# Prompt attention: one copy of turned weights in four moved from ScalarE to VectorE

**Profile.** The page is one execution under the profiler, slowest core; times in us unless marked ns, Lnnn a source line. Parts: engine busy times, 40 slices in busy tenths (PEclk is TensorE's granted clock), DMA queues, the critical chain, the costliest instruction groups (busy, mean ns, idle before and its releaser), DMA issues. The chain is left out here.

```text
span 3054.1 us, 44855 instructions
## 1 busy us (share of the span) xinstructions
PE 2766.3 (91%) x15387; PEld 2218.3 (73%) x15387; DVE 1732.5 (57%) x2290; ACT 909.1 (30%) x1701; POOL 563.7 (18%) x779
## 2 busy tenths in 40 slices
PE   6777899999999989998879789988989999999997
PEld 4456556656656667875544789964989999999997
DVE  7559988989889876217734362563262222222226
ACT  4221111111211214009932541321053333333234
POOL 1010132232232100000033000041003333222223
PEclk8788899999999999999979799999999999999999
DMA  9866799998899841202179431144111111111111
GB/s 356 329 217 189 232 335 313 335 323 300 311 344 323 276 124 35 59 21 78 29 231 325 141 122 35 35 166 145 35 49 42 42 41 41 55 41 45 44 41 56
DMA packets 338067, 478.20 MB, mean 157 GB/s; under 512 B 26454, under 2 KB 215251, under 8 KB 336060
## 3 DMA queue, kind: packets, MB, share of 16 engines
q1 hardware_dynamic: 300036, 349.81, 34.5%
q0 software_dynamic: 37296, 125.54, 11.6%
q10 hardware_dynamic: 552, 0.57, 0.1%
HBM read 453.21 MB, written 22.62 MB: 156 GB/s over the span
## 5 line engine op out<-in xcount | busy, mean ns | idle before, releaser
L88 DVE TENSOR_TENSOR wlo<-raw,whi 128x1024 fp32r<-128x1024 f32 (+1 forms) x184 | 221.0, 1211 | 393.3 <-ACT whi L84 393.3
L111 PE MATMUL banks<-ffn_ghi,whi 128*128 128x344 f32 (+1 forms) x880 | 324.3, 369 | 71.5 <-DVE ffn_glo L1623 40.2
L1831 POOL TENSOR_TENSOR xT<-xT,ffn_down 128x344 f32<-128x344 f32 x264 | 249.0, 945 | 713.6 <-ACT ffn_down L1875 709.2
L84 ACT ACTIVATE whi<-raw 128x1024 fp32r<-128x1024 f32 (+1 forms) x184 | 189.1, 1040 | 588.9 <-PE banks L113 471.8
L111 PE MATMUL banks<-ffn_hhi,whi 128*128 128x344 f32 x1056 | 339.3, 321 | 7.9 <-DVE ffn_hlo L141 5.1
L112 PE MATMUL banks<-ffn_hlo,whi 128*128 128x344 f32 x1056 | 338.0, 320 | 0.0
L113 PE MATMUL banks<-ffn_hhi,wlo 128*128 128x344 f32 x1056 | 338.0, 320 | 0.0
L621 DVE TENSOR_TENSOR ffn_kt<-ffn_kt,ffn_q 128x1024 f32<-128x1024 f32 x256 | 311.6, 1217 | 39.5 <-DMA ffn_kt<-in_cache_k_dram 39.5
L608 POOL DMA_DIRECT2D ffn_vt<-in_cache_v_dram x384 | 206.0, 537 | 651.6 <-issue 637.6
L113 PE MATMUL banks<-ffn_ghi,wlo 128*128 128x344 f32 (+1 forms) x880 | 316.2, 359 | 0.0
L112 PE MATMUL banks<-ffn_glo,whi 128*128 128x344 f32 (+1 forms) x880 | 316.0, 359 | 0.0
(11 more groups left out here) (455 smaller groups left out, 4825.2 us busy)
## 6 DMA issues: line engine op xcount, KB each, us to landing
ffn_kt<-in_cache_k_dram SPq DMA_DIRECT2D x512, 256.0 KB, 4.4
ffn_vt<-in_cache_v_dram POOLq DMA_DIRECT2D x384, 256.0 KB, 5.1
raw<-in_w_ffn_gate_dram SPq DMA_DIRECT2D x44, 512.0 KB, 3.9
raw<-in_w_ffn_up_dram SPq DMA_DIRECT2D x44, 512.0 KB, 4.2
raw<-in_w_ffn_down_dram SPq DMA_DIRECT2D x44, 512.0 KB, 4.7
s_vt<-in_cache_v_dram POOLq DMA_DIRECT2D x64, 256.0 KB, 5.6
s_vt<-in_cache_v_dram SPq DMA_DIRECT2D x64, 256.0 KB, 6.4
a_wide<-in_w_ffn_gate_dram SPq DMA_DIRECT2D x11, 1024.0 KB, 9.9
```

The lines of the kernel that those rows point to most:

```text
L84: act.activation(self.k.whi[c % W_RING][:, 0:self.width], self.slots[s][:, 0:self.width], ACT.Copy).then_inc(self.hi_done, 1)
L88: dve.tensor_tensor(self.k.wlo[c % W_RING][:, 0:self.width], self.slots[self.slot(n, c)][:, 0:self.width], self.k.whi[c % W_RING][:, 0:sel ...
L111: pe.matmul(out, whi, rhi, start=first, stop=False)
L1831: pool.tensor_tensor(x, x, dt_[:, m % DR, 0:n], ALU.add).then_inc(added, 1)
```

**Timings so far.**

| what | number |
|---|---|
| median of three runs | 3057.19 us |
| the profiled execution, its own time / its span | 3055.68 us / 3054.1 us |
| granted TensorE clock, mean | 0.952 |
| busy share of the span: PE, DVE, ACT, POOL | 91%, 57%, 30%, 18% |
| attention, 1376 to 1540 us: PE, DVE, ACT busy | 138.80, 125.33, 144.97 us |
| of these, 1482 to 1500 us (18 us): PE, DVE, ACT busy | 16.45, 14.46, 15.93 us |

**Computes.**

```python
def sb_weights(z, q_pos, k_pos):
    mask = k_pos[None, :] < q_pos[:, None]
    log_keep = jnp.where(mask, jax.nn.log_sigmoid(-z), 0.0)
    after = lax.cumsum(log_keep, axis=z.ndim - 1, reverse=True) - log_keep
    return jnp.where(mask, jnp.exp(jax.nn.log_sigmoid(z) + after), 0.0)
...
        z = jnp.einsum('bqhd,bkhd->bhqk', q_blk, k).astype(F32) * scale + bias_f
        w = sb_weights(z, q_p, k_pos)
        return jnp.einsum('bhqk,bkhd->bqhd', w.astype(v.dtype), v)
```

**Change tried.** The second head's second piece of each step that has two goes from PSUM to `wT` by VectorE. ScalarE leaves it out. VectorE makes the copy of step s - 2 after the scans of step s and before its products. TensorE's waits for copies are split over two semaphores, one for each engine.

```diff
--- before.py
+++ after.py
@@ -2075,6 +2075,16 @@
         of_chunk = lambda s, c: [("turn", s, h, c) for h in range(2)]
         of_step = lambda s: [item for c in range(len(chunks(s))) for item in of_chunk(s, c)]
 
+        by_dve = lambda item: item[0] == "turn" and item[2] == 1 and item[3] == 1
+        taken_dve = self.sem("at_taken_dve")
+
+        def turns_taken(pe, upto):
+
+            turns = [x for x in items[:upto] if x[0] == "turn"]
+            on_dve = sum(by_dve(x) for x in turns)
+            pe.wait_ge(S["taken"], len(turns) - on_dve)
+            if on_dve:
+                pe.wait_ge(taken_dve, on_dve)
         with nc.Block() as block:
             @block.sync
             def _(sp):
@@ -2121,6 +2131,8 @@
                                        bias=bias[:, 2 * j + h:2 * j + h + 1], scale=0.125).then_inc(S["chance"], 1)
 
                 def take(item):
+                    if by_dve(item):
+                        return
                     n = number[item]
                     act.wait_ge(S["turned"], n + 1)
                     if item[0] == "rows":
@@ -2161,18 +2173,33 @@
             @block.vector
             def _(v):
                 v.wait_ge(S["edges"], 1)
-                for s in range(STEPS):
-                    t, n = s % SLOTS, chunks(s)[-1][1]
-                    m = first_chunk[s + 1]
-                    for h in range(2):
-                        v.wait_ge(S["kept"], 2 * m - 1 + h)
-                        back = keep[:, t, h, NP - 1:(NP - n - 1 if n < NP else None):-1]
-                        v.tensor_tensor_scan(back, back, back, 1.0, ALU.mult, ALU.min).then_inc(S["scanned"], 1)
-                    for h in range(2):
-                        v.wait_ge(S["chance"], 2 * m - 1 + h)
-                        v.wait_ge(S["scanned"], 2 * s + h + 1)
-                        v.tensor_tensor(w[:, t, h, 0:n], w[:, t, h, 0:n], keep[:, t, h, NP - n + 1:NP + 1],
-                                        ALU.mult).then_inc(S["weighted"], 1)
+                def take(item):
+                    _, s, h, c = item
+                    n0, n1 = chunks(s)[c]
+                    n = number[item]
+                    v.wait_ge(S["turned"], n + 1)
+                    if s >= 2:
+                        v.wait_ge(S["pv"], s - 1)
+                    v.tensor_copy(wT[:, s % 2, h, n0:n1], ps[4 + n % 2][:, 0:n1 - n0]).then_inc(taken_dve, 1)
+
+                for s in range(STEPS + 2):
+                    if s < STEPS:
+                        t, n = s % SLOTS, chunks(s)[-1][1]
+                        m = first_chunk[s + 1]
+                        for h in range(2):
+                            v.wait_ge(S["kept"], 2 * m - 1 + h)
+                            back = keep[:, t, h, NP - 1:(NP - n - 1 if n < NP else None):-1]
+                            v.tensor_tensor_scan(back, back, back, 1.0, ALU.mult, ALU.min).then_inc(S["scanned"], 1)
+                    if s >= 2:
+                        for item in of_step(s - 2):
+                            if by_dve(item):
+                                take(item)
+                    if s < STEPS:
+                        for h in range(2):
+                            v.wait_ge(S["chance"], 2 * m - 1 + h)
+                            v.wait_ge(S["scanned"], 2 * s + h + 1)
+                            v.tensor_tensor(w[:, t, h, 0:n], w[:, t, h, 0:n], keep[:, t, h, NP - n + 1:NP + 1],
+                                            ALU.mult).then_inc(S["weighted"], 1)
 
             @block.tensor
             def _(pe):
@@ -2200,7 +2227,7 @@
                         if before[0] == "rows":
                             pe.wait_ge(S["v_rows" if before[2] else "k_rows"], before[1] * 2 + before[3] + 1)
                         else:
-                            pe.wait_ge(S["taken"], sum(x[0] == "turn" for x in items[:n - 1]))
+                            turns_taken(pe, n - 1)
                     if item[0] == "rows":
                         _, j, which, half = item
                         for b in range(4):
@@ -2221,7 +2248,7 @@
                         pe.wait_ge(S["v_rows"], 2 * j + 2)
                     if j and qb % 4 == 0:
                         pe.wait_ge(S["out_sb"], 2 * (j - 1) + qb // 4 + 1)
-                    pe.wait_ge(S["taken"], sum(x[0] == "turn" for x in items[:number[of_step(s)[-1]] + 1]))
+                    turns_taken(pe, number[of_step(s)[-1]] + 1)
                     for kb in range(qb + 1):
                         for h in range(2):
                             i = pe.matmul(ps[6 + qb // 4][h * 64:h * 64 + 64, qb % 4 * P:(qb % 4 + 1) * P],
```

**Outcome.** Change in run time: +0.47%.

The changed kernel takes 3068.16 us (median; 3052.88 to 3080.13), the kernel before 3053.69 us over the runs beside it. The ratio is 1.0047, with a 95% interval of 1.0031 to 1.0062: slower by about 14 us, between 9 and 19 us. The profiled execution of the changed kernel has a span of 3061.7 us.

A forecast was written before the change was run, and what follows sets the result against it. ScalarE was taken to set the pace (busy 145 of 164 us). Per pair, 1.8 us freed against 2 to 2.5 us of waiting gave 0 to +0.7 us, about +2 us in all: 3058 us, range 3046 to 3069 us.

The forecast's parts named there:

- The cause of the loss: At each pair's end, the 256-column copy behind VectorE's 1024-column scans frees TensorE's second bank late; TensorE, then ScalarE, wait 2 to 2.5 us.
- The other three sizes of copy: On VectorE, 384- and 512-column copies run at once, freeing ScalarE; the 128-column copy comes about when its bank is next wanted.
- a microsecond off ScalarE is worth up to a microsecond: Around the change ScalarE sets the pace; time freed there shortens the stage by up to its length, if VectorE's slack fits.
- The sum: Per head pair, a wait of 2 to 2.5 us against 1.8 us freed on ScalarE: net 0 to +0.7 us.
- The price of a copy on VectorE: Each moved copy was expected to take much the same on VectorE as on ScalarE, 0.317 to 0.599 us by size.
- The way to the other side: Scores already made hide the delay at the pair's end; the whole 7.1 us comes out, about 3050 us; no separate chance given.

**Why the prediction had the direction and the range right, and the size of the loss wrong.**

The time was put at 3058 us within 3046 to 3069 us, with a change of about +2 us; it came out at 3068.16 us, and the change is 0.47% (0.31% to 0.62%), 14 us. That it would be within 1% held. The size of the change did not: it was seven times the forecast. That the time fell inside the range, with 0.8 us to spare, is luck more than reckoning. The range was as wide as the spread of single runs, and it was built on a median of three runs of the kernel before (3057.19 us) that lies 3.5 us above the median of the 22 (3053.69 us).

**The cause of the loss, foreseen.** The prediction said that the 256-column piece is copied behind the 1024-column scans, that TensorE's second bank comes free late at each pair's end, and that TensorE and then ScalarE wait 2 to 2.5 us. This is what the trace shows: TensorE stands for 2.25 us until VectorE has made the copy at 1417.09, and the attention grows from 167.2 to 179.5 us. The other three sizes of copy went as foreseen, but for one place: VectorE makes the 384 and 512 copies at once, and no wait follows the 128 ones. The exception is the last pair, behind which no short scans come. There the 384 copy lies behind the 1024-column products and TensorE waits 0.84 to 0.93 us for it, once, in the two variants without the late 256 copy that come next. The main cause is also shown by experiment. With only those four copies moved the attention took 180.0 us; with the other twelve moved and these left with ScalarE, 167.2 us; with all sixteen moved, but this one put before the scans instead of after them, 167.1 us. The main cause is the place of four copies in VectorE's order, not the move to VectorE.

**The step that failed most: that a microsecond off ScalarE is worth up to a microsecond.** The sum set 1.8 us a pair of freed ScalarE time against the wait, 7.1 us in all. It was worth nothing. With all 16 copies off ScalarE and no late bank, the attention took 167.1 us against 167.2 us, and the time from one pair's 1024-column scans to the next's was 39.16 us, 39.15 us before. The time freed was also smaller than the sum's. It added up the durations of the copies, but copies in a row overlap: two of 512 columns take 1.09 us and one 0.60 us. Over these 39.16 us ScalarE's busy time fell by 1.4 us, from 35.90 to 34.51 us. The reading rested on ScalarE's busy time, 145 of 164 us, and on VectorE's waits for ScalarE. Both are true of the stage as a whole, but the busy time of each stretch says something else. In the kernel before, behind a pair's end, just where the 384- and 512-column copies come:

```profile
1413.85:1420.70 6.85, 6.85 (x63) 5.05 (x62) 4.65 (x10) 5.63 (x15) 0.00 (x0) 1.00 0.52 144
1453.00:1459.80 6.80, 6.80 (x62) 5.00 (x61) 4.65 (x10) 5.64 (x15) 0.00 (x0) 1.00 0.49 142
```

TensorE (the first number behind the length) is busy for all of the 6.85 us, ScalarE for 5.63. The turned long pieces and the products with the values of the long steps fall on the next pair's short steps, and TensorE is full. With all 16 copies on VectorE and no late bank the same stretch is:

```profile
1414.40:1421.20 6.80, 6.80 (x62) 4.99 (x61) 4.78 (x9) 5.15 (x14) 0.00 (x0) 1.00 0.51 144
```

ScalarE has 0.48 us less to do and TensorE as much as before, and the stretch is 0.05 us shorter. In the long steps the two engines wait for each other, and time freed on one comes back as a wait. That was read from the rows at one place only. A 128-column copy is taken away there, which frees 0.16 us (two such copies in a row take 0.48 us, one 0.31 us). Two lines of ScalarE's timeline show the same block of copies right after it, before:

```profile
1407.10 1.09 ACT L2141 ACTIVATE at_wT<-banks 128x512 f32<-128x512 f32 x2 [0.55 <-PE banks L2214]
```

and after:

```profile
1411.00 1.09 ACT L2153 ACTIVATE at_wT<-banks 128x512 f32<-128x512 f32 x2 [0.71 <-PE banks L2241]
```

The wait for TensorE grew from 0.55 to 0.71 us, by just those 0.16 us.

**The term that was left out: the granted clock behind the wait.** The wait itself was sized right, at 2.25 us, but each pair became longer by 3.2 to 3.4 us (from one pair's 1024-column scans to the next: 39.15 us before; 42.3, 42.5 and 42.5 us after). Behind the wait TensorE's granted clock is 0.61 over 4.4 us (0.66 and 0.67 behind the next two), a mix of its two levels, 2.4 and 1.2 GHz, and this in a stretch where TensorE is busy for 4.1 of 4.4 us. With 16 transposes of no use put into the wait, the clock stayed at 1.00 and a pair took 41.5 us: 2.4 us for the wait, about 0.9 us for the clock. The Trainium skill says, in "TensorE: Matmul & The Clock Gate", in its part on the HAM clock gate, that the gate is set by how busy the array has been recently; the fall from 1.00 to 0.61 right after 2.25 us of no work, and its absence with work put in, agree.

**The price of a copy on VectorE** was taken as ScalarE's, and nearly held: 692 ns to 599 ns at 512 columns, 264 ns to 317 ns at 128. The Trainium skill has, in "VectorE: DVE Perf Modes", in the section on why PSUM operands drop a tier, that VectorE reads fp32 from PSUM at its plain rate; the trace agrees, as the 512-column copy from PSUM (692 ns) is no faster than the product of two SBUF operands of that size (676 ns).

**The sum again.** Four ends of a pair, with 2.4 us of wait and about 0.9 us of clock each, less nothing for freed time: about 13 us. The traces show 12.3 us over the whole attention, or 12.9 us counted from the first long scans. The measured 14 us, with its interval of 9 to 19 us, agrees. The way to the other side, that the late bank be hidden by scores already made, did not occur. TensorE had made the scores of the next pair's first step by 1411.8, but ScalarE takes its sigmoids of them at 1420.59, behind its copies of the k and v rows, and nothing goes past these.

**What to carry to other kernels.**

When work moves to an engine with room, look at where in that engine's order it lands and who wants the buffer next: a 0.4 us copy behind 4.5 us of scans cost the attention about 3 us each time, and nothing that its trace shows when put ahead of them. Before counting freed time as a gain, read the busy time of every engine in the very stretch that is freed; an engine at 88% over the stage need not be the one that sets the pace there. And price a new wait of TensorE with the slower clock behind it, above all where TensorE is then full.

**What had not been expected of the hardware.**

Behind a wait of 2.25 us the granted clock was down for the next 4.4 us (0.61). Eight transposes in it took 2.01 us; in the same order with the wait filled and the clock at 1.00 they took 1.51 us. In the kernel before, shorter waits at the same place (0.83 and 0.25 us) left the clock at 1.00.
